# First RMS norm of a six-layer fp32 forward pass computed by channels, and turns moved ahead at stage boundaries

## The chip, the cores and the metric

One core of one Trainium2 chip. The metric is the device time of one execution in microseconds, the median of several runs. Engine names are those of the profile: PE is TensorE, DVE VectorE, ACT ScalarE, POOL GpSimd, SP SyncE (which here only issues loads and stores).

## What is computed

A model of two blocks over 256 tokens of width 1024, all in float32. The first block has two layers, each with a mixer (an RG-LRU, then gated linear attention) and a convolutional ffn; both are modulated by vectors that come from a conditioning vector c. The second has four layers, each ffn, attention mixer, ffn with layer norms (mixers: dsa, fox, mla, dsa). The change is in the first lines of the first block, and in the order of work where one stage of the second block ends and the next begins.

```python
c_act = jax.nn.silu(c)
mod = (c_act @ ada_w[i] + ada_b[i])[:, None, :]
sh_m, sc_m, gt_m, sh_f, sc_f, gt_f = jnp.split(mod, 6, axis=-1)
h = rmsnorm(x, norm_g[i, 0]) * (1.0 + sc_m) + sh_m
y = rglru_mixer(h, rg_w_in[j], ...)      # h @ w_in, conv4, gates, scan
...
x = layer_norm(ALPHA * x + 0.5 * swiglu(x, ffn1_w13[i], ffn1_w2[i]), ln_g[i, 0], ln_b[i, 0])
```

## The kernel before

The program is 16 stages (`STAGES`: rg, conv0, gla, conv1, ffn, dsa0, ffn, ffn, fox, ...), one after the other. Weights stream through the core once, in blocks `W[u]` of 128 x 2048 (1 MB). Blocks 0 to 7 are `ada_w` for the first shift and scale (even blocks shift, odd ones scale, two rows groups of 128 channels in each); block `u = h + 8` is weight unit h. A block lands in one of three buffers `raw`. For each unit ACT makes a high part `whi` (a copy rounded to fp32r, L1208, `highs`) and POOL the low part `wlo = raw - whi` (L2555); PE multiplies high by high, high by low and low by high. `raw[u]` is free once high and low part of its unit are made, and SP issues the block three further on then (`raw_block`, L2565). `NH = 4` units of high and low parts are held, so ACT may run four units ahead of PE.

The activations are needed with channels on the partitions. `turn` (L481) transposes a normed half of the tokens, 128 x 128 at a time, into PSUM (`acc`); ACT copies it to the high half of `hT` (`turned`, L1249) and DVE makes the low half (L1900, `low_of`). In stage n's first products PE waits for both (`turned_ready`).

The start before: PE sums the shift vector out of the even blocks (L1173), DVE the scale vector out of the odd ones (L2515), PE adds the latter over partitions and spreads it to all of them (`vector_sum`, L496). DVE then scales and shifts x row by row (`first_norm`, L1867 and L1871), token half by token half, PE turns it, and the first unit (`chan`, L514) begins. POOL holds back the low part of unit 1 until that norm is done (`quiet`, L2546).

The other modulation vectors are summed out of `ada_w` in 80 "pieces" (0.5 MB each, `piece(n)`, L1782) on DVE beside the work of the first stages; in the first stage DVE does pieces 0 to 23 between the steps of the RG-LRU: pieces 0 to 3, then for each of four channel groups the convolution (L2080), a piece and a low part. The gates (L731) take banks of PSUM that the sigmoids (L1420) free, and ACT comes to the sigmoids after the last convolution. On SP, blocks and pieces are issued in one fixed order: pieces 0 to 2 behind unit 2, pieces 3 to 5 behind block 12 (unit 4).

At a boundary of the second block DVE and ACT do the layer norm of token half 0 while PE still sums half 1; `turn(n + 1, 0)` is called when some matmuls of half 1 are left (`early`: 4 in an ffn's `close`, 8 in an attention stage), so that its copies are made beside them. `between` does the second half's turn inside the next stage's first product, when 6 matmuls of its half 0 are left. ACT's order there is `boundary` (L1255).

## Time and profile before

| | us |
|---|---|
| runs | 2697.21, 2698.54, 2702.05 (median 2698.54) |
| the profiled execution | 2696.43 |
| its span | 2694.6 |
| PE busy | 2627.7 (98% of the span) |
| DVE, ACT, POOL busy | 996.8, 1384.1, 1991.0 |
| mean granted PE clock | 0.993 |

The span is one execution as the hardware profiler saw it; the profiled execution's own time is 1.8 us longer than its span. Busy shares are averages over stages with different limits. PE is idle for 67 us of the span.

### The profile page before, as it was taken

The numbers are of one execution on the slowest core, as the hardware profiler recorded it, in microseconds if no ns is written. First come the engines' busy times: TensorE is split into PE (matmuls) and PEld (weight loads), VectorE is DVE, ScalarE is ACT, GpSimd is POOL, SyncE is SP. The second block draws the span as 40 slices with busy tenths as digits, with TensorE's granted clock in tenths as the row PEclk, the third lists the DMA queues.
The fourth block names the chain that finished last, engine by engine and source line by source line (L and its number), as shares of the span: only waits on it lengthen the run. The fifth ranks groups of instructions, "written<-read, shape, count | busy, mean of one in ns | idle before, by whom it ended". The sixth has DMA issues, their size and how long they took to land.

```text
span 2694.6 us, 35998 instructions
## 1 busy us (share of the span) xinstructions
PE 2627.7 (98%) x15016; PEld 2265.7 (84%) x15016; DVE 996.8 (37%) x1698; ACT 1384.1 (51%) x1650; POOL 1991.0 (74%) x486
## 2 busy tenths in 40 slices
PE   7999999999999999999999999999999999999998
PEld 4889987899888788888888888888888888878887
DVE  5868866533212461121124311212541121245212
ACT  3754554655545555454454544544554454455543
POOL 3767775887887748878874687887658878774885
PEclk8999999999999999999999999999999999999999
DMA  8869843655554526546553455555435555553553
GB/s 330 305 229 361 322 164 110 220 211 176 207 194 162 203 94 219 188 175 215 188 199 130 157 192 196 189 190 184 158 125 193 196 189 189 186 188 110 203 188 110
DMA packets 80389, 521.76 MB, mean 194 GB/s; under 512 B 8908, under 2 KB 9292, under 8 KB 24420
## 3 DMA queue, kind: packets, MB, share of 16 engines
q1 hardware_dynamic: 72884, 492.72, 50.8%
q10 hardware_dynamic: 7344, 26.74, 2.5%
q8 instruction: 119, 1.95, 0.3%
q14 instruction: 42, 0.34, 0.0%
HBM read 518.38 MB, written 1.05 MB: 193 GB/s over the span
## 4 chain that ended last, share of the span: by engine, by line
PE 87%; DVE 6%; ACT 3%; DMA 2%; POOL 1%; issue 1%; SPq 0%; DVEq 0%; ACTq 0%
PE acc L562 17%; PE acc L605 15%; PE mb L539 11%; PE cb L539 11%; PE cb L514 10%; PE mb L541 6%; PE cb L541 6%; PE mb L657 2%; ACT whi L1208 1%; PE acc L894 1%; POOL wlo L2555 1%; DMA raw<-in_w 1%; DMA AR<-in_a 1%; PE acc L514 1%; DVE hT L1900 1%; PE mb L879 1%
## 5 line engine op out<-in xcount | busy, mean ns | idle before, releaser
L2555 POOL TENSOR_TENSOR wlo<-raw,whi 128x2048 fp32r<-128x2048 f32 (+1 forms) x482 | 1990.8, 4145 | 680.2 <-ACT whi L1208 615.1
L1208 ACT ACTIVATE whi<-raw 128x2048 fp32r<-128x2048 f32 x428 | 818.7, 1915 | 583.2 <-PE cb L539 236.2
L562 PE MATMUL acc<-whi,ARR 128*128 128x512 f32 x1312 | 366.8, 392 | 0.0
L539 PE MATMUL mb<-hT,whi 128*128 128x512 f32 x1280 | 319.2, 392 | 0.5 <-DVE ARR L1900 0.2
L539 PE MATMUL cb<-hT,whi 128*128 128x512 f32 x1280 | 318.3, 391 | 0.0
L562 PEld LDWEIGHTS acc<-whi,ARR 128*128 128x128 f32 x1312 | 245.7, 188 | 52.9 <-issue 2.9
L514 PE MATMUL cb<-hT,whi 128*128 128x256 f32 x1536 | 280.8, 285 | 0.0
L539 PEld LDWEIGHTS mb<-hT,whi 128*128 128x128 f32 x1280 | 234.8, 188 | 48.5 <-issue 3.6
L539 PEld LDWEIGHTS cb<-hT,whi 128*128 128x128 f32 x1280 | 235.4, 188 | 45.3
L605 PE MATMUL acc<-whi,hT 128*128 128x512 f32 (+2 forms) x960 | 258.6, 380 | 9.9 <-DVE hT L1900 6.6
L1969 DVE TENSOR_TENSOR cb<-cb,AR 128x512 f32<-128x512 f32 x80 | 56.0, 700 | 553.0 <-ACT AR L1216 552.9
L514 PEld LDWEIGHTS cb<-hT,whi 128*128 128x128 f32 x1536 | 241.8, 193 | 3.6 <-issue 2.0
L514 PE MATMUL cb<-hT,wlo 128*128 128x256 f32 x768 | 218.1, 284 | 0.0
L605 PEld LDWEIGHTS acc<-whi,hT 128*128 128x128 f32 x960 | 169.0, 188 | 45.2 <-issue 10.6
L562 PE MATMUL acc<-wlo,ARR 128*128 128x512 f32 x656 | 202.4, 390 | 0.0
L1969 DVE TENSOR_TENSOR mb<-mb,AR 128x512 f32<-128x512 f32 x80 | 56.0, 700 | 380.3 <-ACT AR L1216 380.3
L541 PEld LDWEIGHTS cb<-hT,wlo 128*128 128x128 f32 x1280 | 165.1, 191 | 6.2
L541 PE MATMUL cb<-hT,wlo 128*128 128x256 f32 x1280 | 169.5, 284 | 0.0
L541 PEld LDWEIGHTS mb<-hT,wlo 128*128 128x128 f32 x1280 | 164.1, 191 | 6.2
L541 PE MATMUL mb<-hT,wlo 128*128 128x256 f32 x1280 | 166.1, 283 | 0.0
L514 PEld LDWEIGHTS cb<-hT,wlo 128*128 128x128 f32 x768 | 148.0, 193 | 0.0
L562 PEld LDWEIGHTS acc<-wlo,ARR 128*128 128x128 f32 x656 | 123.2, 188 | 25.7
(336 smaller groups left out, 3342.9 us busy)
## 6 DMA issues: line engine op xcount, KB each, us to landing
raw<-in_w SPq DMA_DIRECT2D x436, 1024.0 KB, 4.8
AR<-in_a ACTq DMA_DIRECT2D x35, 512.0 KB, 6.3
AR<-in_a SPq DMA_DIRECT2D x29, 512.0 KB, 5.6
z<-in_a ACTq DMA_DIRECT2D x16, 512.0 KB, 6.9
gb<-in_lng SPq DMA_DIRECT2D x12, 512.0 KB, 5.7
gb<-in_lnb SPq DMA_DIRECT2D x12, 512.0 KB, 6.8
gb<-in_normg SPq DMA_DIRECT2D x8, 512.0 KB, 7.3
x<-in_x SPq DMA_DIRECT2D x1, 1024.0 KB, 8.4
```

The lines of the kernel that those rows point to most:

```text
L514: ins = pe.matmul(to[:, j * 256:j * 256 + 256], a[:, w], y[:, k, :], start=k == 0 and m == 0, stop=k == 7 and m == 2)
L539: ins = pe.matmul(to[j], wh[:, w], hT[:, k, :], start=k == 0, stop=j == 1 and k == 7)
L541: ins = pe.matmul(to[j][:, 0:256], wl[:, w], hTh[:, k, :], start=False, stop=j == 0 and k == 7)
L562: ins = pe.matmul(acc[:, 2 * t + c, 0:c1 - c0], xs[y], a[:, kk * width + c0:kk * width + c1], start=first and kk == 0 and m == 0, stop=las ...
L605: ins = pe.matmul(acc[:, 2 * t + c, at:at + c1 - c0], xs[y], a[:, kk * width + c0:kk * width + c1], start=opens and kk == 0 and m == 0, st ...
L657: ins = pe.matmul(to, y[:, k, tk], a[:, kk * 512:kk * 512 + 512], start=k == 0 and m == 0, stop=k == 7 and m == 2)
L879: ins = pe.transpose(to[:, m * 128:m * 128 + 128], s3[:, j, kt * 128:kt * 128 + 128], ident)
L894: ins = pe.matmul(to[:, hd % 8 * 64:hd % 8 * 64 + 64], PT[name][i % len(PT[name])][:, (j * (t + 1) + kt) * 128:(j * (t + 1) + kt) * 128 + ...
L1208: ac.activation(whi[i % NH][:, :], raw[u % NR][:, :], ACT.Copy).then_inc(*up(s_hi, ("hi", i)))
L1900: dv.tensor_tensor(dst, src, high.bitcast(F32), ALU.subtract).then_inc(*up(s_dv, *names))
L1969: dv.tensor_tensor(a, a, c3(tmp(1, i), 2), ALU.add).then_inc(*up(s_dv, *names))
L2555: po.tensor_tensor(wlo[i % NH][:, sl], raw[(i + NADA) % NR][:, sl], whi[i % NH][:, sl].bitcast(F32), ALU.subtract).then_inc(*up(s_lo, *([( ...
```

## The change

The first norm is done by channels. DVE sums both vectors, shift and scale, out of all eight `ada` blocks, each of which now has a place of its own (three in `raw`, four in the arena AR, one in z), so SP issues them all at once, with x behind the first two. ACT scales the rows of x by the inverse root alone (into `gb`), PE turns them during the sums (`first_turns`), and then adds both sums over partitions with the vector as the stationary operand, which leaves a value per channel (16 products of one column). DVE applies scale and shift per channel in PSUM (`first_modulation`), pair of channel groups by pair; `first_chan` computes unit 0 pair by pair, all products with the high weights first and those with the low ones after, so that it begins without the low part. Piece 0 stands between DVE's sums and the modulation, pieces 0 to 2 are issued behind unit 0, softplus's long part comes after the modulation, and POOL's low part of unit 1 no longer waits for the norm.

At the boundaries: `early` 4 becomes 8 in an ffn's `close` and 8 becomes 16 in an attention stage; `between` comes at 10 left for narrow products (dsa's index part, mla's latents); and before an attention stage ACT makes the next high part ahead of the second norm.

```diff
@@ -225,14 +225,16 @@
-    if v < 2:
-        return adscale[:, half * 512:half * 512 + 512]
     if v in (8, 9, 10):
...
 shift_row = AR[:, 12288:13312]
-adscale = AR[:, 0:1024]
+adscale, adshift = AR[:, 0:1024], AR[:, 11264:12288]
+nought = AR[:, 12288:12800]
+ada = [raw[u][:, :] for u in range(NR)] + [AR[:, 1024 + 2048 * i:3072 + 2048 * i] for i in range(4)]
+ada += [z[:, :, :].rearrange("p a b -> p (a b)")]
@@ -613,7 +624,7 @@
                             ins.then_inc(*up(s_mm, *names))
-                        if between and t == 0 and left[0] == 6:
+                        if between and t == 0 and left[0] == (6 if width == 1024 else 10):
                             between()
@@ -628,7 +639,7 @@
-        early = [(4 if n > 3 else 0, lambda: turn(n + 1, 0))] if n + 1 < LAST else []
+        early = [(8 if n > 3 else 0, lambda: turn(n + 1, 0))] if n + 1 < LAST else []
         rows_units(kss, lh, ll, ready, ("sum", n), last=True,
@@ -711,10 +722,28 @@
+    def first_chan(key):
+        h = block[0]
+        block[0] += 1
+        wh, wl = whi[h % NH], wlo[h % NH]
+        to = view(key)
+        for late in range(2):
+            q.wait_ge(*on("lo" if late else "hi", h))
+            for k in range(8):
+                pair_ready(k // 2)
+                for j in range(2):
+                    w = slice(k * 256 + j * 128, k * 256 + j * 128 + 128)
+                    for a, y in ((wl, hTh),) if late else ((wh, hTh), (wh, hTl)):
+                        ins = pe.matmul(to[:, j * 256:j * 256 + 256], a[:, w], y[:, k, :],
+                                        start=False, stop=late == 1 and k == 7 and j == 1)
+        ins.then_inc(*up(s_mm, ("unit", h), ("full", key)))
+        hook(h)
     def rglru(n):
-        turn(n, 1)
         for j in range(4):
-            chan(("rgx", j), ("acc", j), n)
+            (first_chan(("rgx", j)) if j == 0 else chan(("rgx", j), ("acc", j), n))
@@ -934,7 +963,7 @@
                    beside=beside, every=max(1, 46 // len(rest)), at_half=beside,
-                   early=[(8, lambda: turn(n + 1, 0))] if n + 1 < LAST else [])
+                   early=[(16, lambda: turn(n + 1, 0))] if n + 1 < LAST else [])
@@ -1163,25 +1192,29 @@
-    to = [claim(("mb", 0), ("vec", 0, 0)), claim(("cb", 0), ("vec", 0, 1))]
...
+    def first_turns():
+        for i in range(4):
+            to = claim(("acc", i), ("turn", 0, i))
+            for t in range(2):
+                q.wait_ge(*on("normed", 0, t))
+            for k in (2 * i, 2 * i + 1):
+                for t in range(2):
+                    c = k % 2 * 256 + t * 128
+                    ins = pe.transpose(to[:, c:c + 128], gb[t][:, k * 128:k * 128 + 128], ident)
+            ins.then_inc(*up(s_mm, ("full", ("turn", 0, i))))
+    q.wait_ge(*on("nought"))
+    to = claim(("mb", 0), ("rgx", 0))
+    pe.matmul(to, nought[:, 0:128], nought, start=True, stop=False)
     q.wait_ge(*on("c0"))
...
+    first_turns()
+    for i, (key, src) in enumerate((("shift", adshift), ("scale", adscale))):
+        to = claim(("cb", i), (key,))
+        q.wait_ge(*on("added", i))
+        for c in range(8):
+            ins = pe.matmul(to[:, c:c + 1], src[:, c * 128:c * 128 + 128], ones[:, 0:1], start=True, stop=True)
+        ins.then_inc(*up(s_mm, ("full", (key,))))
     for n, name in enumerate(STAGES):
@@ -1231,7 +1264,7 @@
             names = [("free", (("sum", b - 1), t))] if b else []
-            ac.activation(acc_t(t), x[:, t, :], ACT.Square, accum_out=ss).then_inc(*up(s_ac, *names))
+            ac.activation(acc_t(t) if b else gb[t][:, :], x[:, t, :], ACT.Square, accum_out=ss).then_inc(*up(s_ac, *names))
             q.wait_ge(*now(s_ac))
@@ -1277,6 +1310,8 @@
                         turned(b, 0)
+                        if STAGES[b] != "ffn":
+                            highs(h - 1 + NH)
@@ -1393,7 +1428,10 @@
         h = FIRST[n]
-        second(n)
+        for i in range(4):
+            q.wait_ge(*on("modulated", i))
+            copy(hTh[:, 2 * i:2 * i + 2, :], c3(acc[:, i, :], 2), ("hTh", 0, i))
+        highs(h - 1 + NH)
         warm(ACT.Sigmoid)
@@ -1743,8 +1781,10 @@
         norm(0, t)
-    highs(1)
-    turned(0, 0)
+    for t in range(2):
+        q.wait_ge(*on("rooted", t))
+        copy(gb[t][:, :], x[:, t, :], ("normed", 0, t), scale=small(f"rs{t}", 1))
+    highs(0)
     for n, name in enumerate(STAGES):
@@ -1856,20 +1896,38 @@
         s = small(f"rs{t}", 1)
-        q.wait_ge(*on("x", 0, t))
         q.wait_ge(*on("root", 0, t))
-        dv.reciprocal(s, s).then_inc(*up(s_dv))
...
+        dv.reciprocal(s, s).then_inc(*up(s_dv, ("rooted", t)))
+    def first_modulation():
+        shift8, scale8 = small("shift8", 8), small("scale8", 8)
+        q.wait_ge(*on("full", ("shift",)))
+        dv.tensor_tensor(shift8, cb[0][:, 0:8], pvc("adb", 0, 8), ALU.add).then_inc(*up(s_dv, ("free", ("shift",))))
+        q.wait_ge(*on("full", ("scale",)))
+        dv.tensor_tensor(scale8, cb[1][:, 0:8], pvc("adb", 8, 8), ALU.add).then_inc(*up(s_dv, ("free", ("scale",))))
+        chain()
+        dv.scalar_tensor_tensor(out=scale8, in0=scale8, scalar=1.0, in1=pvc("ng", 0, 8), op0=ALU.add,
+                                op1=ALU.mult).then_inc(*up(s_dv))
+        chain()
+        def modulated(i):
+            q.wait_ge(*on("full", ("turn", 0, i)))
+            for k in (2 * i, 2 * i + 1):
+                at = acc[:, i, k % 2 * 256:k % 2 * 256 + 256]
+                dv.tensor_scalar(at, at, scale8[:, k:k + 1], shift8[:, k:k + 1], ALU.mult, ALU.add).then_inc(
+                    *up(s_dv, *([("modulated", i)] if k % 2 else [])))
+        def low(i):
+            q.wait_ge(*on("hTh", 0, i))
+            low_of(hTl[:, 2 * i:2 * i + 2, :], c3(acc[:, i, :], 2), hTh[:, 2 * i:2 * i + 2, :], ("hTl", 0, i),
+                   ("free", ("turn", 0, i)))
+        modulated(0)
+        for i in range(1, 4):
+            modulated(i)
+            low(i - 1)
+        low(3)
@@ -2053,14 +2109,13 @@
     def rglru(n):
-        turned(n, 1)
-        todo = iter(range(24))
+        todo = iter(range(1, 24))
...
-        some(4)
+        some(3)
         for j in range(4):
@@ -2503,31 +2558,28 @@
     dv.memset(ep5, 1e-5).then_inc(*up(s_dv, ("eps",)))
+    softplus_begin()
+    dv.memset(nought, 0.0).then_inc(*up(s_dv, ("nought",)))
+    q.wait_ge(*on("cact"))
+    for u in range(NADA):
+        v, to = u % 2, (adshift, adscale)[u % 2]
+        q.wait_ge(*on("ada", u))
+        for k in (u - v, u - v + 1):
+            src = ada[u][:, (k % 2) * 1024:(k % 2) * 1024 + 1024]
+            if k:
+                chain()
+                dv.scalar_tensor_tensor(out=to, in0=src, scalar=c8[:, k:k + 1], in1=to, op0=ALU.mult,
+                                        op1=ALU.add).then_inc(
+                    *up(s_dv, *([("adaused", u)] if k % 2 else []), *([("added", v)] if k == 7 else [])))
+            else:
+                dv.tensor_scalar(to, src, c8[:, k:k + 1], None, ALU.mult).then_inc(*up(s_dv))
+        if u == 4:
+            first_norm(0)
+            first_norm(1)
+    piece(0)
+    first_modulation()
     softplus()
-    q.wait_ge(*on("cact"))
-    for k in range(8):
...
-    for half in range(2):
-        vector_half(0, half)
-    boundary(0)
     for n, name in enumerate(STAGES):
@@ -2543,7 +2595,7 @@
-    quiet = {FIRST[b] + 2 if b else 1: b for b in range(LAST) if b < 5 or not in_psum(b, 1)}
+    quiet = {FIRST[b] + 2: b for b in range(1, LAST) if b < 5 or not in_psum(b, 1)}
@@ -2563,17 +2615,19 @@
     def raw_block(u):
-        if u >= NR:
-            i = u - NR - NADA
-            if i < 0:
-                q.wait_ge(*on("adaused", u - NR))
-            else:
-                q.wait_ge(*on("hi", i))
-                q.wait_ge(*on("lo", i))
+        i = u - NR - NADA
+        if i < 0:
+            q.wait_ge(*on("adaused", u % NR))
+        else:
+            q.wait_ge(*on("hi", i))
+            q.wait_ge(*on("lo", i))
         sp.dma_start(raw[u % NR][:, :], W[u, :, :]).then_inc(*up(s_raw[u % NR], ("raw", u), by=16))
+    def ada_block(u):
+        sp.dma_start(ada[u], W[u, :, :]).then_inc(*up(s_ada[u], ("ada", u), by=16))
     def row(r):
-        if r > 1:
+        if r > 2:
             q.wait_ge(*on("rowfree", r - 2))
@@ -2590,18 +2644,20 @@
     sp.dma_start(pv[:, :], pvd).then_inc(*up(s_pv, ("pv",), by=16))
-    raw_block(0)
-    raw_block(1)
+    ada_block(0)
+    ada_block(1)
+    sp.dma_start(x[:, :, :], xin.rearrange("(t p) d -> p t d", p=P)).then_inc(
+        *up(s_x, ("x", 0, 0), ("x", 0, 1), by=16))
     sp.dma_start(cn[:, 0:384], cnd[:, 0:384]).then_inc(*up(s_c0, ("c0",), by=16))
     sp.dma_start(adr, adab.rearrange("v (h d) -> (v h) d", h=2)).then_inc(*up(s_adr, ("adr",), by=16))
-    for u in range(2, NADA + NU):
+    for u in range(2, NADA):
+        ada_block(u)
+    for u in range(NADA, NADA + NU):
         raw_block(u)
         h = u - NADA
-        if u == 5:
-            sp.dma_start(x[:, :, :], xin.rearrange("(t p) d -> p t d", p=P)).then_inc(
-                *up(s_x, ("x", 0, 0), ("x", 0, 1), by=16))
-            row(0)
-        if h == 2:
+        if h == 0:
+            q.wait_ge(*on("adaused", 6))
+            q.wait_ge(*on("full", ("turn", 0, 3)))
             for n in range(NB):
```

The start on DVE. Here `AR<-raw,sm,AR` is a sum into shift or scale, `mb<-AR,sm` and the two behind it are a piece. Before, behind softplus:

```order
L2520 TENSOR_SCALAR AR<-raw,sm 128x1024
L2526 SCALAR_TENSOR_TENSOR AR<-cn,AR 24x512 x2
L2515 SCALAR_TENSOR_TENSOR AR<-raw,sm,AR 128x1024 x7
L1773 COPY AR<-mb 128x512
L1773 COPY AR<-cb 128x512
L1861 RECIPROCAL sm<-sm 128x1
L1777 SCALAR_TENSOR_TENSOR gb<-cb,gb 128x512
L1867 SCALAR_TENSOR_TENSOR z<-x,sm,gb 128x512
L1871 TENSOR_TENSOR z<-z,AR 128x512
```

and now, from the two inverse roots on:

```order
L1900 RECIPROCAL sm<-sm 128x1 x2
L2572 SCALAR_TENSOR_TENSOR AR<-AR,sm 128x1024 x4
L2572 SCALAR_TENSOR_TENSOR AR<-z,sm,AR 128x1024 x2
L1831 TENSOR_SCALAR mb<-AR,sm 128x512
L1836 SCALAR_TENSOR_TENSOR mb<-cn,mb 24x512
L1839 SCALAR_TENSOR_TENSOR mb<-AR,sm,mb 128x512
L1906 TENSOR_TENSOR sm<-cb,pv 128x8
L1908 TENSOR_TENSOR sm<-cb,pv 128x8
L1910 SCALAR_TENSOR_TENSOR sm<-sm,pv 128x8
L1918 TENSOR_SCALAR acc<-acc,sm 128x256 x4
L1958 TENSOR_TENSOR hT<-acc,hT 128x2x256
```

The row-wise norm is gone; a piece and the modulation by channels stand behind the last sum.

ACT at the entry into dsa0 (`whi<-raw` is a high part, `hT<-acc` the copies of a turned half, `z,sm<-acc,sm` the square of a norm). Before:

```order
L1208 ACTIVATE whi<-raw 128x2048 x2
L1216 ACTIVATE hT<-acc 128x4x128 x2
L1245 ACTIVATE z,sm<-acc,sm 128x1024
L1247 ACTIVATE sm<-sm 128x1
L1216 ACTIVATE hT<-acc 128x4x128 x2
L1208 ACTIVATE whi<-raw 128x2048
```

and now:

```order
L1241 ACTIVATE whi<-raw 128x2048 x2
L1249 ACTIVATE hT<-acc 128x4x128 x2
L1241 ACTIVATE whi<-raw 128x2048
L1278 ACTIVATE z,sm<-acc,sm 128x1024
L1280 ACTIVATE sm<-sm 128x1
L1249 ACTIVATE hT<-acc 128x4x128 x2
```

One high part has moved ahead of the second half's norm.

## Rows read from the trace of the kernel before

**Rows 1.** The page, part 4: the chain that ended last, by engine
```profile
PE 87%; DVE 6%; ACT 3%; DMA 2%; POOL 1%; issue 1%; SPq 0%; DVEq 0%; ACTq 0%
```

**Rows 2.** Waits of PE, whole span: line, waited for, us in total, times, longest
```profile
PE acc L605 <- DVE hT L1900: 6.6, 11, 1.1
PE acc L489 <- DVE x L1894: 5.6, 7, 0.9
```

**Rows 3.** Timeline of PE: start us, us, line, operation, [idle before <- releaser]
```profile
28.85 2.07 PE L1173 MATMUL mb<-raw,sm 128*128 128x512 f32 x2 [3.85 <-DMA raw<-in_w]
...
41.62 1.12 PE L489 MATMUL acc<-cn,z 128*128 128x128 f32 x4 [2.35 <-DVE z L1871]
...
48.72 0.77 PE L514 MATMUL acc<-hT,whi 128*128 128x256 f32 x2 [0.77 <-DVE hT L1900]
...
81.58 0.50 PE L731 MATMUL acc<-ARR,whi 128*128 128x256 f32 x2 [1.66 <-ACT AR L1420]
```

**Rows 4.** Timeline of DVE, first stage
```profile
31.32 2.61 DVE L2515 SCALAR_TENSOR_TENSOR AR<-raw,sm,AR 128x1024 f32<-128x1024 f32 x2 [6.64 <-DMA raw<-in_w]
...
39.17 1.67 DVE L1867 SCALAR_TENSOR_TENSOR z<-x,sm,gb 128x512 f32<-128x512 f32 x1
...
46.69 2.61 DVE L1900 TENSOR_TENSOR hT<-acc,hT 128x512 fp32r<-128x512 f32 x4
...
58.37 0.76 DVE L1799 SCALAR_TENSOR_TENSOR mb<-AR,sm,mb 128x512 f32<-128x512 f32 x1 [3.33 <-DMA AR<-in_a]
...
88.78 0.69 DVE L2093 TENSOR_TENSOR AR<-cb,AR 128x512 f32<-128x512 f32 x1 [0.40 <-ACT cb L1420]
```

**Rows 5.** Timelines of ACT, POOL and SP's queue, first stage
```profile
33.80 1.91 ACT L1208 ACTIVATE whi<-raw 128x2048 fp32r<-128x2048 f32 x1 [5.04 <-DMA raw<-in_w]
...
35.78 4.50 POOL L2555 TENSOR_TENSOR wlo<-raw,whi 128x2048 fp32r<-128x2048 f32 x1 [35.34 <-ACT whi L1208]
...
46.85 13.73 POOL L2555 TENSOR_TENSOR wlo<-raw,whi 128x2048 fp32r<-128x2048 f32 x3 [6.57 <-DVE z L1871]
...
51.49 0.33 SPq L2573 DMA_DIRECT2D raw<-in_w  x1
```

**Rows 6.** DMA in 40 slices of 0 to 34 us; below, weight blocks issued at 35
```profile
GB/s 0 0 204 289 405 434 434 434 395 393 397 424 395 48 0 77 145 424 453 424 434 386 463 424 434 357 443 400 386 280 381 414 424 424 443 424 424 424 366 0
...
DMA to landing us min/median/max: 4.8/5.9/7.0
```

**Rows 7.** Windows: us, busy (count) by engine, PEclk, DMA share, GB/s
```profile
28.85:34.40 5.55, 5.55 (x7) 2.45 (x8) 2.57 (x2) 0.60 (x1) 0.00 (x0) 0.50 0.76 320
...
81.58:87.74 6.16, 6.16 (x48) 5.95 (x49) 5.84 (x10) 4.52 (x12) 1.28 (x1) 1.00 0.65 219
```

**Rows 8.** Timelines about the entry into the first dsa stage
```profile
844.59 4.60 POOL L2555 TENSOR_TENSOR wlo<-raw,whi 128x2048 fp32r<-128x2048 f32 x1 [0.94 <-ACT whi L1208]
...
860.72 0.51 PE L605 MATMUL acc<-whi,hT 128*128 128x256 f32 x2 [0.70 <-DVE hT L1900]
...
862.03 1.12 ACT L1245 ACTIVATE z<-acc,sm 128x1024 f32<-128x1024 f32 x1 [2.25 <-DVE sm L1883]
...
864.66 1.28 DVE L1894 SCALAR_TENSOR_TENSOR x<-acc,sm,gb 128x1024 f32<-128x1024 f32 x1
...
869.10 0.51 PE L605 MATMUL acc<-whi,hT 128*128 128x256 f32 x2 [0.81 <-DVE sm L2366]
...
870.04 18.34 POOL L2555 TENSOR_TENSOR wlo<-raw,whi 128x2048 fp32r<-128x2048 f32 x4 [4.90 <-ACT whi L1208]
...
879.37 0.70 PE L605 MATMUL acc<-whi,hT 128*128 128x512 f32 x2 [0.83 <-POOL wlo L2555]
```

**Rows 9.** Timelines of PE and DVE between two ffn stages
```profile
1184.81 1.07 PE L605 MATMUL acc<-whi,ARR 128*128 128x512 f32 x4
...
1188.20 1.21 DVE L1880 SCALAR_TENSOR_TENSOR z<-x,acc 128x1024 f32<-128x1024 f32 x1
...
1192.87 1.06 PE L489 MATMUL acc<-cn,x 128*128 128x128 f32 x8 [0.68 <-DVE x L1894]
```

More of the change, by code:

```diff
@@ L247, in program @@
         s_raw = [sem(f"s_raw{i}") for i in range(NR)]
+        s_ada = [sem(f"s_ada{i}") for i in range(NADA)]
         s_gb = [sem(f"s_gb{i}") for i in range(2)]
@@ L485, in turn @@
                     to = claim(("acc", 2 * t + half), ("turn", b, t, half))
-                    q.wait_ge(*(on("normed", b, t, half) if b == 0 else on("normed", b, t)))
+                    q.wait_ge(*on("normed", b, t))
                     for j in range(4):
@@ L492, in vector_sum @@
             def vector_sum(v, half, at=None):
-                to = claim(at or bank("cb" if v < 2 else "mb"), ("vec", v, half))
+                to = claim(at or bank("mb"), ("vec", v, half))
                 q.wait_ge(*on("added", v, half))
@@ L509, in chan @@
                     for k in range(8):
-                        for t in range(2):
-                            turned_ready(b, t, k // 4)
+                        if b:
+                            for t in range(2):
+                                turned_ready(b, t, k // 4)
+                        else:
+                            pair_ready(k // 2)
                         w = slice(k * 256 + j * 128, k * 256 + j * 128 + 128)
@@ L1745, in scalar_program @@
                 norm(0, t)
-            highs(1)
-            turned(0, 0)
+            for t in range(2):
+                q.wait_ge(*on("rooted", t))
+                copy(gb[t][:, :], x[:, t, :], ("normed", 0, t), scale=small(f"rs{t}", 1))
+            highs(0)
             for n, name in enumerate(STAGES):
@@ L1858, in first_norm @@
                 s = small(f"rs{t}", 1)
-                q.wait_ge(*on("x", 0, t))
                 q.wait_ge(*on("root", 0, t))
-                dv.reciprocal(s, s).then_inc(*up(s_dv))
-                for half in range(2):
-                    sl = slice(half * 512, half * 512 + 512)
-                    if t == 0:
-                        vector_half(1, half)
-                    chain()
-                    dv.scalar_tensor_tensor(out=z[:, t, sl], in0=x[:, t, sl], scalar=s, in1=mod_row(1)[:, sl], op0=ALU.mult,
-                                            op1=ALU.mult).then_inc(
-                        *up(s_dv, *([("rowfree", 0)] if t and half else [])))
-                    chain()
-                    dv.tensor_tensor(z[:, t, sl], z[:, t, sl], mod_row(0)[:, sl], ALU.add).then_inc(
-                        *up(s_dv, ("normed", 0, t, half), *([("normed", 0, t)] if half else [])))
+                dv.reciprocal(s, s).then_inc(*up(s_dv, ("rooted", t)))
@@ L2024, in out_units, with softplus_begin @@
                 unit(h + 1)
-            def softplus():
-                lam, e1, s1, s2 = pvc("lam", 0, 8), small("lp1", 8), small("lp2", 8), small("lp3", 8)
+            def softplus_begin():
+                lam, e1 = pvc("lam", 0, 8), small("lp1", 8)
                 q.wait_ge(*on("pv"))
@@ L2031, in softplus @@
                     *up(s_dv, ("lam",)))
+            def softplus():
+                lam, e1, s1, s2 = pvc("lam", 0, 8), small("lp1", 8), small("lp2", 8), small("lp3", 8)
                 q.wait_ge(*on("elam"))
@@ L2528, in vector_program @@
-            for half in range(2):
-                vector_half(0, half)
-            boundary(0)
+            softplus_begin()
[16 more added lines that the diff above has]
+                    first_norm(1)
@@ L2752, in lay_out @@
     put("bal", ch(a["gla_b_alpha"][0]))
+    put("adb", np.concatenate([ch(v) for v in a["ada_b"].reshape(12, D)[0:2]], axis=1))
+    put("ng", ch(a["norm_g"][0, 0]))
     put("qn", ch(a["mla_q_norm_g_2"][0]))
```

59 lines of the change are left out of this document (12 added, 47 removed).

## The prediction

> **What bounds the kernel now.** I read the chain of waits first: 87% of it is TensorE [rows 1]. So the time is TensorE's matmuls at a fixed pace plus the stretches in which TensorE stands still, and a change pays only where it shortens those. TensorE's waits come next [rows 2]: apart from the first loads they are small and repeat at the stage boundaries, 11 waits for low parts of hT and 7 for the normed x. Then the timelines, engine by engine. The first real product starts at 48.72 us, so everything ahead of it is start-up. Later in the first stage TensorE waits 1.66 us at 81.58 for the sigmoids [rows 3]. VectorE is the reason, since the sigmoids follow its convolutions: it runs without a gap from 59.9 us, once a 3.33 us wait for piece 3 is over, until 88.78 [rows 4]. **The first stage is thus set by VectorE, and VectorE by the landing of piece 3.** SyncE issues piece 3 just behind weight block 12, which waits until GpSimd has made the low part of unit 1 and frees its buffer: the low parts begin at 46.85 (three in 13.73, 4.58 each), and block 12 is issued at 51.49 [rows 5].
>
> **The start, step by step.** *Loads.* Before, block 8 (unit 0) landed at 33.8 [rows 5]. The queue stood nearly empty for about 3.2 us (the slices with 48, 0, 77 and 145 GB/s), because blocks waited for three buffers; full slices move about 430 GB/s, 2.45 us a block [rows 6]. The change loads without waiting and drops one 0.5 MB row (1.2 us): 33.8 - 3.2 - 1.2 = 29.4, and bytes over rate (10.96 MB) give 28.8; I take 29. Block 2 lands six blocks before it, at 14.2.
> *Sums.* VectorE now does 16 sums of 1024 columns. From block 2 on there are 12, at 1.30 each (two take 2.61) [rows 4]; a block takes 2.6 and lands every 2.45, so VectorE is late: 14.2 + 12 x 1.30 + 0.4 (two reciprocals) = 30.2. The TensorE sums that go were beside the loads and give nothing of their own.
> *Turns.* The reciprocals stand behind block 4 (22.0 + 0.3). Two scaled copies on ScalarE are new in form; they touch 1024 columns, so half of a 1.91 high part each [rows 5]: 24.4. Sixteen turns at 0.28 each (four take 1.12) [rows 3]: 28.9, hidden behind the sums.
> *The transposing sums.* Sixteen one-column products are in no row. They load 128 columns of weights like a turn, so at most 0.28 each; the lower bound is nothing. The last eight follow the last sum: 30.2 + 2.2 = 32.4. Only they are on the path.
> *The piece.* SyncE sends piece 0 only after turn 3, at 28.9, and the queue is empty by then. A 1 MB block alone needs at least 4.8 us [rows 6], half of it 3.6: it lands at 32.5, later than the 32.4 for which VectorE waits anyway. Piece 0 is three operations like the 0.76 at 58.37 [rows 4], 2.4 with their gaps, and stands ahead of the modulation: 34.9. So of its price 2.4 us is on the path, where the words of the change would have it free; between 0 and 4 is possible.
> *Modulation.* Three tiny operations, 0.7. Eight scalings in place of 256 columns are in no row: the bounds are half of 0.76, the 512-column form [rows 4], and the 0.65 of a whole low part (four in 2.61) [rows 4]; I take 0.4. The last pair is ready after 8 x 0.4 and two low parts of 0.65: 34.9 + 0.7 + 3.2 + 1.3 = 40.1. ScalarE copies (0.6), then makes unit 1's high part (1.9): 42.6. GpSimd's low part: 47.2 [rows 5]. Block 12 is issued 4.2 us earlier than before, and piece 3, the convolutions and the sigmoids follow by the same 4.2.
> TensorE starts unit 0 near 38, at half clock, and ends it by 46 to 47; unit 1 waits for its low part at 47.2. That is about 9 us ahead of before, of which 5 are lost again: TensorE has 24 us of work up to the sigmoid wait (four times 48 matmuls of 256 columns, at most 6.16 each [rows 7]), reaches it at 71.2 and stands until 81.58 - 4.2 = 77.4. Softplus moves behind the modulation (about 3.3 us) and hides in the wait for piece 3. Pieces 1 to 3, rows 1 and 2 and blocks 9 to 12 keep their order on SyncE.
> *What the long wait costs.* Before, TensorE waited 1.66 and ran the next 48 matmuls in 6.16 at full clock [rows 7]. After a wait of 3.85 ended at 28.85 [rows 3], it ran 5.55 us at a granted clock of 0.50, which is 1.2 GHz [rows 7]. A wait of 6.2 should give the latter: 3 to 5.5 us at half clock lose 1.5 to 2.8, and VectorE already waited 0.40 for the last of these gates at 88.78 [rows 4], so it passes on. I take 2.0; none is the lower bound. **Net of the first stage: 4.2 - 2.0 = 2.2 us**, which then stays, since TensorE carries the chain afterwards.
>
> **The boundaries.** *Into attention (four).* The turn comes four matmuls sooner, 0.92 us (four take 1.07 with the tail of the last [rows 9]), more than the 0.70 waited at 860.72 [rows 8]; x was ready. But the second token half does not come sooner: the square at 862.03 starts by then anyway, since the high part now placed ahead of it (1.9, from the end of the sum at 860.72 - 0.70 = 860.0) ends at 861.9. x is ready at 864.66 + 1.28 = 865.94 as before [rows 8], and the second turn, now four matmuls and 0.70 sooner, is reached before that and waits about 0.8. What it gains is the stretch for which it stood ready behind x before, about 0.4 of the time to 869.10. At 879.37 the wait of 0.83 for GpSimd goes to near nothing, because its low part no longer starts at 870.04, behind a high part made after the second turn, but about five us sooner: 0.75. Both dsa stages: 2 x 1.15 = 2.3. In mla the first product is narrower and x comes well ahead of the second turn, so two waits like the 0.70 of 860.72 go: 1.4. In fox the second half waits for the same high part and the gained 0.70 comes back as a wait: 0. Sum 3.7.
> *Between ffns (three).* The norm started at 1188.20, behind the low parts, though the sum was full near 1187.7 (1184.81 and four matmuls, eight turns and four matmuls, some 0.95 each); now it starts with the sum, and of the 0.68 at 1192.87 [rows 9] 0.4 goes: 1.2. *Out of attention (four).* The turn had eight matmuls already; between 0 and 0.4 each, 0.2 taken: 0.8.
> **Sum: 2.2 + 3.7 + 1.2 + 0.8 = 7.9 us.** The profiled execution took 2696.43 us (span 2694.6), 2.1 under the median of the runs, 2698.54. 2696.4 - 7.9 = 2688.5; on the median, **2690.6**.
>
> **Rivals.** All times are on the median, and 0.2%, about what a measurement here can tell from none, is 5.4 us.
> *More comes through.* The clock stays full over the sigmoid wait: 4.2 + 5.7 = 9.9, 2688.6. With piece 0 landed in time too: 12, 2686.5. For it, a wait of 1.66 us cost no clock; against it, one of 3.85 did. Chance 0.16.
> *The moves at the boundaries shift waits and little more.* Each gained wait comes back at the next turn, as I expect for fox: half of 5.7, in all 5.0 or less, 2693.5. For it: both halves wait for the same norm chain. Chance 0.16.
> *GpSimd against VectorE.* The low part of unit 0 no longer waits for the norm. If it starts before VectorE's last sum, that sum waits it out. Beside GpSimd's 35.78 to 40.28 a scaling of 0.75 took 1.67 [rows 4, 5]. It would cost up to 4.5: 7.9 - 4.5, 2695.1. Against it: the high part ends at 29 + 1.9 = 30.9, and the last sum starts at 28.9, a margin of 2. Chance 0.06. The Trainium skill, SBUF — State Buffer, Who interferes with whom, has this as a rule that speaks against dropping that wait: VectorE instructions with two SBUF inputs and GpSimd instructions that read SBUF block each other for a whole instruction. By that rule the trace's 1.67 is a wait for GpSimd's end, and it roughly agrees, as only 0.56 us of it lie behind 40.28.
> *Slower.* At the four entries ScalarE's high part now stands ahead of the square of the second norm. If its block lands late, the norm, the turn and TensorE wait one for one. It begins to cost when the block lands after 860.1; it is issued when the low part before it ends, at 844.59 + 4.60 = 849.2 [rows 8], and 4.8 to 7.0 us bring it to 856 at the latest [rows 6]. Four entries at 3.3 us each beyond the 4 spare would turn 7.9 gained into 5.4 lost, 2704. Chance 0.03.
> *It does not do what it says.* The first product starts ten us sooner, and nothing of it reaches the end, because the VectorE chain does not move (piece 0 late by 4 more): 5.7 - 2, 2694.8. Chance 0.04.
>
> **How the numbers follow.** The forecast has 0.55. Faster is the forecast, the first rival and a little of the second: 0.74. Same: most of the second, the third, the fifth and the lower edge of the forecast: 0.23. Slower 0.03. The range: below, piece 0 free and full clock with 1.5 more from the boundaries and 0.5 of scatter, 2684.5; above, no gain from the first stage and 3 from the boundaries, 2695.5. The dearer rivals stay out.
>
> **What would show it.** Right: the last sum ends near 30, TensorE's first product of unit 0 starts near 38, VectorE waits for piece 0 near 32 and for piece 3 near 50 to 54, TensorE stands about 6 us near 71 to 77 for the sigmoids and then shows a granted clock of 0.5; low-part waits at 860 are gone, with a wait for x at the next turn; at 1192 a wait of 0.2 to 0.3. Wrong: a first-stage end that comes less than 1 or more than 5 us earlier, a VectorE sum much over 1.3, a ScalarE high part that waits for a load at an attention entry.

## The result, and the profile after

| | before | changed |
|---|---|---|
| median of the runs, us | 2700.09 (11 runs, 2696.45 to 2706.0) | 2706.66 (11 runs, 2702.37 to 2709.45) |
| profiled execution, us | 2696.43 | 2706.76 |
| its span, us | 2694.6 | 2705.0 |

The ratio is 1.0021, 95% interval 1.0012 to 1.003: the changed kernel is **slower by 6.6 us**, where 7.9 less was forecast. The profiled execution of before lay 3.7 us under its median and that of the change on its median; the traces are thus 10.3 us apart, of which 6.6 are the change's by the medians.

The chain of waits of the changed kernel still belongs to TensorE (it was 87%, [rows 1]):

```profile
PE 86%; DVE 6%; ACT 4%; DMA 2%; POOL 1%; issue 1%; SPq 0%; DVEq 0%; ACTq 0%
```

TensorE's timeline of the changed kernel (start, length, idle time ahead and its releaser in brackets), to set against [rows 3]:

```profile
38.87 6.77 PE L739 MATMUL mb<-hT,whi 128*128 128x256 f32 x32 [4.44 <-ACT hT L1249]
48.39 0.47 PE L525 MATMUL acc<-hT,whi 128*128 128x256 f32 x2 [0.84 <-POOL wlo L2607]
71.32 2.07 PE L504 MATMUL mb<-AR,cn 128*128 128x512 f32 x2 [11.19 <-DVE cb L2135]
89.87 0.58 PE L760 MATMUL acc<-ARR,whi 128*128 128x256 f32 x1 [3.22 <-ACT AR L1458]
150.80 2.05 PE L504 MATMUL mb<-AR,cn 128*128 128x512 f32 x2 [7.16 <-DVE AR L1846]
```

The first product starts at 38.87, nearly ten us sooner than 48.72, as forecast. Then TensorE stands for 11.19 us at 71.32 for a convolution (L2135), and the sigmoid wait ends at 89.87, not at 77.4. At the end of the stage it stands 7.16 for a vector sum. VectorE's timeline shows what came between; against [rows 4]:

```profile
28.43 2.60 DVE L2572 SCALAR_TENSOR_TENSOR AR<-z,sm,AR 128x1024 f32<-128x1024 f32 x2
31.89 0.75 DVE L1831 TENSOR_SCALAR mb<-AR,sm 128x512 f32<-128x512 f32 x1 [0.85 <-DMA AR<-in_a]
...
41.05 1.44 DVE L1958 TENSOR_TENSOR hT<-acc,hT 128x512 fp32r<-128x512 f32 x2
...
43.46 18.89 DVE L2100 SCALAR_TENSOR_TENSOR sm<-sm 128x8 f32<-128x8 f32 x7
...
68.11 1.90 DVE L2135 SCALAR_TENSOR_TENSOR AR<-mb,pv,AR 128x255 f32<-128x255 f32 x4
```

Seven operations on eight columns are 18.89 us "busy". Line 2100 is softplus's polynomial, one operation per term, each on the result of the last. In the kernel before the same seven stand at 6 us, while GpSimd has nothing to do:

```profile
6.17 1.38 DVE L2044 SCALAR_TENSOR_TENSOR sm<-sm 128x8 f32<-128x8 f32 x7
```

GpSimd's timeline of the changed kernel shows what runs beside them now, four low parts without a gap, 4.57 us each [rows 5]:

```profile
43.65 18.27 POOL L2607 TENSOR_TENSOR wlo<-raw,whi 128x2048 fp32r<-128x2048 f32 x4 [7.48 <-ACT whi L1241]
```

The first convolution starts at 68.11; before it was 59.8, and the forecast's 4.2 less would have been 55.6:

```profile
59.82 1.90 DVE L2080 SCALAR_TENSOR_TENSOR AR<-acc,pv,AR 128x255 f32<-128x255 f32 x4
```

The boundaries gave back only 3.2 of this: the changed trace is 13.56 us late at 364.49 (350.93 before) and no later when the second block begins, and 10.35 late at the last exit from attention. Before, then changed:

```profile
350.93 1.06 PE L489 MATMUL acc<-cn,z 128*128 128x128 f32 x8 [0.83 <-DVE z L1853]
...
2506.77 1.06 PE L489 MATMUL acc<-cn,x 128*128 128x128 f32 x8 [0.87 <-DVE x L1894]
```

```profile
364.49 1.06 PE L497 MATMUL acc<-cn,z 128*128 128x128 f32 x8 [0.84 <-DVE z L1893]
...
2517.12 1.07 PE L497 MATMUL acc<-cn,x 128*128 128x128 f32 x8 [0.68 <-DVE x L1952]
```

### The profile page after: what moved, and what is told of

Same layout as the page of the kernel before. It is cut to its first block, busy times and chain, and to the rows that moved or that the text cites. A ratio compares the mean times of both kernels' runs of the same rounds, so it can differ in the third digit from the quotient of the medians.

```text
span 2705.0 us, 36002 instructions
## 1 busy us (share of the span) xinstructions
PE 2613.7 (97%) x15010; PEld 2265.8 (84%) x15010; DVE 1016.3 (38%) x1704; ACT 1385.7 (51%) x1652; POOL 1990.8 (74%) x486
## 4 chain that ended last, share of the span: by engine, by line
PE 86%; DVE 6%; ACT 4%; DMA 2%; POOL 1%; issue 1%; SPq 0%; DVEq 0%; ACTq 0%
PE acc L573 17%; PE acc L616 15%; PE mb L550 10%; PE cb L525 10%; PE cb L550 10%; PE mb L552 5%; PE cb L552 5%; PE mb L668 2%; ACT whi L1241 2%; PE acc L525 1%; DMA raw<-in_w 1%; PE acc L923 1%; DVE hT L1958 1%; PE acc L497 1%; PE mb L908 1%; PE cb L668 1%
```

## Theory and rivals

**Theory: the shared port.** A VectorE operation that reads two SBUF tiles can't run beside a GpSimd operation that reads SBUF; one of the two waits until the other has ended. The chained operations of softplus slip in one at a time where one low part ends and the next begins. The first of the seven starts at 43.46, ahead of the first low part (43.65); four wait for a low part each; two run behind the last (61.92): 0.2 + 4 x 4.57 + 0.4 = 18.9. Rivals: late loads of pieces hold VectorE and softplus stands in their shadow; the moved boundaries cost the time; the new first norm does.

## Experiments

Each ratio is that of the medians to the kernel before, run beside it (2699.7 to 2700.3).

**1. Softplus ahead.** The changed kernel, softplus's long part at the start again.

```
             softplus_begin()
+            softplus()
             dv.memset(nought, 0.0)...
...
             first_modulation()
-            softplus()
```

> The changed kernel with softplus's long part at the program's start again, as in the kernel before. Theory (the shared port): where the changed kernel has it, softplus's 15 small chained operations that read two SBUF tiles each lie beside GpSimd's four back-to-back low parts (43.65 to 61.92) and wait for them; the seven of one group took 18.9 us there and 1.38 us in the kernel before at 6 us. At the start GpSimd has nothing to do, so the seven take 1.4 to 2 us, the first convolution starts at 50 to 57 us instead of 68.1, the 11.19 us wait of TensorE at 71 for mb0's vector sum is gone, and the DVE wait of 7.2 us at 150 falls with it; of the 17 us that VectorE gets back 8 to 14 reach the end (less about 2 for a clock that then runs at half speed elsewhere): 2692 to 2698 us, faster than the changed kernel by 0.3 to 0.5%. Rival 1 (late pieces of weights hold VectorE, softplus only stands in their shadow): the convolutions start at 66 or later, 2704 to 2707. Rival 2 (the moved boundaries cost the time): unchanged, 2706.

2694.59 us (12 runs), ratio to before 0.9982 (0.9972 to 0.9992): 12.1 us under the changed kernel. Its VectorE timeline:

```profile
6.17 1.38 DVE L2100 SCALAR_TENSOR_TENSOR sm<-sm 128x8 f32<-128x8 f32 x7
...
54.44 0.76 DVE L1839 SCALAR_TENSOR_TENSOR mb<-AR,sm,mb 128x512 f32<-128x512 f32 x1 [8.56 <-DMA AR<-in_a]
55.23 0.75 DVE L1846 SCALAR_TENSOR_TENSOR AR<-AR,sm,mb 128x512 f32<-128x512 f32 x1
55.89 1.90 DVE L2135 SCALAR_TENSOR_TENSOR AR<-mb,pv,AR 128x255 f32<-128x255 f32 x4
```

The convolutions start at 55.89, on the forecast's 55.6, 12.2 us ahead of 68.11, and the medians are 12.1 us apart: softplus's place accounts for more than the 6.6 us that the change lost, and the rival of the late pieces falls. That 12.2 and 12.1 agree so closely is in part luck. The two traces are 12.3 us apart at 352.22 and 364.49 but 8.7 at the end (spans 2696.3 and 2705.0), because this one lost time later, part of it from 352 to 370, where its granted clock was 0.71 (0.81 in the changed kernel's like stretch). The wait for piece 3 in which softplus was to hide is real, 8.56 us. Of my own expectation here one part was wrong: TensorE's wait at the stage's end did not shrink (6.48, at 137.73). More on it below.

**2. One operand in PSUM.** Softplus stays where the change puts it, and only the tile of the square that it multiplies by (`s2`) lies elsewhere.

```
-lam, e1, s1, s2 = pvc("lam", 0, 8), small("lp1", 8), small("lp2", 8), small("lp3", 8)
+lam, e1, s1, s2 = pvc("lam", 0, 8), small("lp1", 8), small("lp2", 8), cb[0][:, 256:264]
```

> The changed kernel with softplus where it is, but its square s2 in PSUM instead of SBUF, so the seven chained operations of the polynomial read one SBUF tile and one of PSUM; three others still read two of SBUF. Theory (only an operation with two SBUF inputs waits for GpSimd): the group of seven falls from 18.9 us to about 1.4 to 3 us although GpSimd's low parts still run beside it; the remaining operations with two SBUF inputs may wait for one low part each (4.6 us); the convolutions start at 52 to 62; 2693 to 2702 us. Rival (every VectorE operation on SBUF, or every small one, is held while GpSimd is busy, or something else than the operands holds it): the seven take 15 to 19 us as before, 2706 us.

2694.64 us (10 runs), 0.9978 (0.9969 to 0.9987). VectorE's timeline, then GpSimd's:

```profile
43.52 1.35 DVE L2100 SCALAR_TENSOR_TENSOR sm<-sm,cb 128x8 f32<-128x8 f32 x7
44.90 3.43 DVE L2102 SCALAR_TENSOR_TENSOR sm<-sm 128x8 f32<-128x8 f32 x1
48.37 0.17 DVE L2104 TENSOR_SCALAR cb<-pv 128x8 f32<-128x8 f32 x1
48.57 0.16 DVE L2106 SCALAR_TENSOR_TENSOR sm<-sm,cb 128x8 f32<-128x8 f32 x1
48.77 4.14 DVE L2108 TENSOR_SCALAR sm<-sm 128x8 f32<-128x8 f32 x1
```

```profile
43.71 18.32 POOL L2607 TENSOR_TENSOR wlo<-raw,whi 128x2048 fp32r<-128x2048 f32 x4 [7.49 <-ACT whi L1241]
```

GpSimd runs as before, and the seven take 1.35 us in place of 18.89. The one behind them, with both inputs in SBUF, takes 3.43 and ends at 48.33; the first low part ended near 43.71 + 4.58 = 48.29. So it is the second SBUF operand that makes such an operation wait for GpSimd: the theory is shown. Line 2108 adds something: it reads a single SBUF tile and still took 4.14, to the next end of a low part (52.87). The convolutions start at 57.86 here, 2.0 us later than in experiment 1, and the medians are the same (2694.64, 2694.59): two microseconds at this place don't show in the time.

**3. The port in the kernel before.** Softplus's long part is moved behind VectorE's part of the old first norm, and nothing else.

```
-            softplus()
+            softplus_begin()
...
             boundary(0)
+            softplus()
```

> The kernel before, with only softplus's long part moved behind VectorE's part of the first norm (about 49 us), where GpSimd's low parts run back to back from 46.85 to 60.6 (3 of them, then more with gaps). Theory (the shared port): the seven chained operations of line 2044, 1.38 us in the kernel before at 6 us, take 10 to 16 us here, in steps of a low part (4.6 us); the first convolution, at 59.8 in the kernel before, starts at 66 to 75, the first stage's last pieces land 5 to 12 us later, and the run is at 2704 to 2712 us. Rival (the new first norm's own pieces and loads hold softplus, not its place beside GpSimd): the seven take under 3 us, and the run is within 2 us of the kernel before.

2714.07 us (4 runs), 1.005 (1.0034 to 1.0067): 13.8 us slower. VectorE, then GpSimd:

```profile
48.32 3.52 DVE L2037 TENSOR_SCALAR sm<-sm 128x8 f32<-128x8 f32 x1
51.87 0.20 DVE L2039 RECIPROCAL sm<-sm 128x8 f32<-128x8 f32 x1
52.10 4.18 DVE L2041 TENSOR_TENSOR sm<-sm 128x8 f32<-128x8 f32 x1
56.32 4.42 DVE L2043 TENSOR_TENSOR sm<-sm 128x8 f32<-128x8 f32 x1
60.77 0.17 DVE L2045 TENSOR_SCALAR sm<-sm 128x8 f32<-128x8 f32 x1
60.98 1.38 DVE L2048 SCALAR_TENSOR_TENSOR sm<-sm 128x8 f32<-128x8 f32 x7
```

```profile
47.28 13.42 POOL L2560 TENSOR_TENSOR wlo<-raw,whi 128x2048 fp32r<-128x2048 f32 x3 [6.57 <-DVE z L1871]
```

The size of the wait came as the theory had it, 3.52 + 4.18 + 4.42 = 12.1 us in steps that end with low parts (51.75, 56.23, 60.70), but in operations ahead of the seven: GpSimd was done when these came, and they took 1.38, which my expectation had as one of the rival's two signs. The two with 4.18 and 4.42 read two SBUF operands (line 2043 the same tile twice), the one with 3.52 a single tile. The same lines that are dear here cost 0.17 at 42 us in the changed kernel, a moment before its low parts begin, so it is the neighbour that counts. The price fell on the tokens: the last low parts of hT stood behind softplus in VectorE's order, and TensorE waited 15.62 us for them, so the time, 2714.07, is above the 2704 to 2712 that I expected:

```profile
63.99 0.77 PE L514 MATMUL acc<-hT,whi 128*128 128x256 f32 x2 [15.62 <-DVE hT L1900]
```

**4. Boundaries alone, first norm alone.** The kernel before with only the moves at the boundaries (between() at 10 matmuls, the turn at 8 and at 16, the high part ahead); and experiment 1's kernel with these undone.

> The kernel before with only the moves at the boundaries (turns and high parts ahead), the first norm as it was. Theory: the trace of the changed kernel gave back 3.2 us between the first and the last boundary, so this runs 2.5 to 4 us under the kernel before (0.9985 to 0.999, near 2697). What the prediction had: 5.7 us. Rival (the moved boundaries only shift waits): within 1 us of the kernel before. Rival (they cost time, and the loss of the whole change is theirs): 2703 or more.

> The new first norm with softplus at the start, and every boundary as in the kernel before. Theory: the first norm is worth what the first experiment has over the boundaries alone, 1 to 4 us under the kernel before (the prediction had 2.2 for it); so 2696 to 2699. The first stage's end is set by transfers: its last piece lands at 132 to 136 us as in the kernel before (135.6), though the convolutions start 4 us sooner. Rival (nothing of the first norm reaches the end): within 0.7 us of the kernel before. Rival (the whole 4 us do): 2695 or less.

Boundaries: 2695.48 us (12 runs), 0.9984 (0.9976 to 0.9993). First norm: 2696.89 us (12 runs), 0.999 (0.998 to 0.9999). Both parts gain, 4.3 and 3.4 us, with 2 to 3 us of uncertainty each; experiment 1, which has both, gained 5.2 in its median, which that uncertainty allows. The rival that the boundaries or the new norm cost the time falls. In the trace of the first norm alone, ScalarE issues the first of the stage's last three pieces at 120.97 us (124.55 before) and the 3.6 us persist, 143.65 for 147.21 at the next stage's first product. I had expected the stage's last piece to be used as before (135.57); it was used near 132.2.

**5. Exits back.** In the traces with the turn at 16 matmuls left (changed, experiments 1 and 2, boundaries alone), each exit from attention has a new wait of TensorE for hT. The changed kernel's TensorE, then ScalarE, then VectorE at the first exit:

```profile
1014.59 0.47 PE L668 MATMUL mb<-whi,hT 128*128 128x512 f32 x1 [0.65 <-DVE hT L1958]
1019.63 1.06 PE L497 MATMUL acc<-cn,x 128*128 128x128 f32 x8 [0.68 <-DVE x L1952]
```

```profile
1011.32 1.92 ACT L1241 ACTIVATE whi<-raw 128x2048 fp32r<-128x2048 f32 x1 [1.70 <-PE acc L616]
1013.14 1.06 ACT L1249 ACTIVATE hT<-acc 128x512 fp32r<-128x512 f32 x2
```

```profile
1014.95 1.21 DVE L1938 SCALAR_TENSOR_TENSOR z<-x,acc 128x1024 f32<-128x1024 f32 x1
```

The turn now stands ahead of matmuls that end the sum's third unit. Their end releases a buffer to ScalarE's high part, and the copies of the turned half stand behind that high part: they start at 1013.14, VectorE's low parts and then its second norm (1014.95) follow. So the sooner turn makes the copies later: they start 35.41 us behind the last wait inside the attention stage (977.73), where in the kernel before it is 34.49 (1000.02 against 965.53). Experiment 1's kernel with the 16 put back to 8:

```
-                           early=[(16, lambda: turn(n + 1, 0))] if n + 1 < LAST else [])
+                           early=[(8, lambda: turn(n + 1, 0))] if n + 1 < LAST else [])
```

> The first experiment's kernel with the turn on the way out of the four attention stages back at 8 matmuls left instead of 16. Theory: with 16 left the next stage's copies wait behind ScalarE's high part and the exit costs 0.45 us more than in the kernel before, four times, so this is 1.5 to 2 us under the first experiment, and the 0.65 us waits of TensorE for hT at 1014, 1517, 1999 and 2512 are gone. Rival (the exit's waits are made good later, off the path): the same as the first experiment within 0.5 us.

**2689.02 us** (5 runs, 2687.81 to 2693.27), 0.9959 (0.9947 to 0.9971): 10.8 us under the kernel before. The waits of 0.65 are gone. From a wait inside each attention stage (the same one in every trace) to the wait for x behind its exit it takes 41.22, 48.93, 49.12 and 42.01 us, as in the kernel before (41.20, 48.93, 49.08, 42.05); the changed kernel took 0.70, 0.18, 0.69 and 0.69 more than that. That is 2.3 us in all, where I expected 1.5 to 2. The medians of experiments 1 and 5 are 5.6 apart. The rest has no cause in the edit that I can show: their traces are already 6.3 us apart at 352.22 and 345.92, where the two programs have not differed yet, so single executions scatter by that much.

**6. Copies ahead of the high part.** The other remedy: keep the 16 and let ScalarE copy first.

```
                         if t == 0:
+                            if STAGES[b - 1] != "ffn":
+                                turned(b, 0)
                             highs(h - 2 + NH)
-                            if b < LAST:
+                            if b < LAST and STAGES[b - 1] == "ffn":
                                 turned(b, 0)
```

> The first experiment's kernel (the turn on the way out of attention at 16 matmuls left), but ScalarE copies the turned half ahead of the high part of unit h-2 there. Theory: the copies then start as soon as the turn is done, the wait of TensorE for hT at the four exits (0.65 us) goes, and the exits cost 0.5 to 0.9 us less each than in the first experiment: 2 to 3.5 us under it, level with the fourth experiment or up to 1 us under it. Rival (the exit is set by the second norm's row, which does not depend on the copies): the wait for x grows by what the one for hT loses, and the time is the first experiment's within 0.7 us. Rival (the high part, now later, holds GpSimd's low part): a new wait for whi or wlo of 0.5 us or more behind each exit.

2713.23 us (6 runs), 1.0048 (1.0032 to 1.0063): a miss, 18.6 us over experiment 1, by the last of the rivals that I had named, and far beyond its size. TensorE, ScalarE, GpSimd and VectorE at the first exit:

```profile
1002.80 0.77 PE L668 MATMUL mb<-whi,hT 128*128 128x512 f32 x1 [3.58 <-issue]
```

```profile
996.16 5.51 ACT L1241 ACTIVATE whi<-raw 128x2048 fp32r<-128x2048 f32 x3
```

```profile
998.16 10.04 POOL L2609 TENSOR_TENSOR wlo<-raw,whi 128x2048 fp32r<-128x2048 f32 x2 [32.12 <-ACT whi L1241]
```

```profile
1000.72 3.07 DVE L1948 SCALAR_TENSOR_TENSOR x<-z,sm,gb 128x1024 f32<-128x1024 f32 x1
...
1003.90 5.39 DVE L1954 SCALAR_TENSOR_TENSOR x<-x,sm,gb 128x1024 f32<-128x1024 f32 x1
```

The call I had taken for one high part makes three there (5.51 us). Held back behind the copies, they hold GpSimd's low parts: TensorE's wait of 3.58 ends at 1002.80, when the first of the two must have ended (998.16 + about 4.6). The low parts now lie on the second norm: an operation of 1.28 us takes 5.39, and the pair itself takes 10.04 where it took 9.16 in experiment 1. The port again, on full-sized operations, and with a wait on both sides.

**7. The end of the first stage.** Its last piece was used at times up to 4 us apart in traces whose programs were alike up to there (136.04 in experiment 1, 132.25 in experiment 5), and the next stage's first product starts 6 us apart (148.47, 142.29). Three kernels on experiment 5's: pieces 3 to 5 loaded a unit sooner; pieces 13 to 16, or 21 to 23, cut to an eighth (the first in SyncE's piece(), the last likewise in ScalarE's load(), where m < 24). The two with cut pieces leave a part of the computation out.

```
-    for n, h in zip(range(NB, 21), (4, 4, 4, 5, ...
+    for n, h in zip(range(NB, 21), (3, 3, 3, 5, ...
```

```
+    cut = 64 if n in (13, 14, 15, 16) else 512
-    sp.dma_start(rows_of(n), A2[n, :, :, :])
+    sp.dma_start(rows_of(n)[:, :, 0:cut], A2[n, :, :, 0:cut])
```

> The fourth experiment's kernel (softplus ahead, exits back) with pieces 3, 4 and 5 issued behind the weights of unit 3 instead of unit 4, so at 36.7 us instead of 48.8. Theory: piece 3 then lands at 42 to 44 instead of 54.4 and VectorE's wait of 8.7 us for it is gone; the convolutions start at 47 to 50 instead of 55.9; the transfer engines are busy over 0.8 of 45 to 60 us instead of 0.72 and the first stage's last pieces land 1 to 4 us sooner (128 to 132): 1 to 3 us under the fourth experiment, 2686 to 2689. Rival (the last pieces are set by how the queue's bytes are laid out later, not by the total): they land at 132 to 136, and the time is the fourth experiment's within 1 us.

> The fourth experiment's kernel (softplus ahead, exits back) with pieces 13 to 16 of the modulation's weights cut to an eighth: 1.8 MB less in the first stage. Part of the computation is left out (those weights are stale). Theory A (the first stage's end follows the bytes moved before it): 1.8 MB at 320 KB per us are 5.5 us, so the last piece is used at 126 to 129 us instead of 132.3 to 136.0, and the run is at 2683 to 2686. Theory B (the last three pieces go from ScalarE's queue when its order comes to them, at 121 us, and are used 10.4 to 15.5 us behind that, whatever was moved before): issued at 120.5 to 121.5, the last used at 131 to 136, and the time is the fourth experiment's 2689 within 2 us.

> The fourth experiment's kernel with pieces 21, 22 and 23, the last of the first stage, cut to an eighth. Part of the computation is left out (those weights are stale). Theory B: they still go at 121 to 124.5 us but land sooner, the last is used at 126 to 130 us, TensorE's wait for the vector sum behind it falls from 2.97 (6.48 in the first experiment, 7.16 in the changed kernel) to under 1, and the run is 2.5 to 5 us under the fourth experiment's 2689, at 2684 to 2687, with less spread between runs. Theory A (what is set is the bytes before): 1.3 MB less are 4 us and give about the same, so this run alone does not part A from B, the one before does. Rival C (the stage's end hangs on VectorE's own work behind the pieces): the last used at 130 or later, time unchanged.

| kernel | us (runs) | first of the last three pieces issued | last piece used | between |
|---|---|---|---|---|
| before | 2700.09 (11) | 124.55 | 135.57 | 11.0 |
| changed | 2706.66 (11) | 133.62 | 149.12 | 15.5 |
| experiment 1 | 2694.59 (12) | 121.58 | 136.04 | 14.5 |
| experiment 5 | 2689.02 (5) | 121.28 | 132.25 | 11.0 |
| pieces 3 to 5 sooner | 2689.26 (6) | 117.90 | 130.87 | 13.0 |
| 13 to 16 short | 2690.57 (6) | 120.49 | 132.45 | 12.0 |
| 21 to 23 short | 2685.67 (4) | 121.56 | 132.1 | 10.5 |

Experiment 5's timelines of ScalarE's queue and of VectorE show the two ends:

```profile
121.28 0.39 ACTq L1330 DMA_DIRECT2D AR<-in_a  x1
```

```profile
132.25 0.75 DVE L1839 SCALAR_TENSOR_TENSOR mb<-AR,sm,mb 128x512 f32<-128x512 f32 x1 [0.70 <-DMA AR<-in_a]
```

With 1.8 MB less to move ahead of them, the three loads were issued at 120.49 (121.28 in experiment 5) and the last piece was used at 132.45: in this trace the stage's end does not follow the bytes ahead of it, and theory A of the expectation falls. It follows the moment at which ScalarE's order comes to those three loads, plus 11.0 to 15.5 us where they are whole (the five traces that the table leaves out lie at 11.2 to 12.9). Cutting these very pieces gave 3.3 us in the median and runs only 3.0 us apart, but the last was still used at 132.1, not at 126 to 130 as I had expected; so their landing is not all of it, and VectorE's own order may be the rest, which was not tried. Loading pieces 3 to 5 sooner did what it should at its place (piece 3's operation at 46.03 in place of 54.51, convolutions at 49.28 in place of 55.9) and brought the three loads forward by 3.4 us, of which 1.4 were left at the last piece and nothing in the median.

## Why the prediction was wrong

- **The step that failed:** "Softplus moves behind the modulation (about 3.3 us) and hides in the wait for piece 3". The wait was there (8.56 us in experiment 1), but softplus was given the length that it has beside an idle GpSimd. Beside four low parts it took 20.8 us (42.41 to 63.24); less the 8.6 of its cover, that delayed the convolutions by 12.2, and the time by 12.1 between the medians. The prediction itself had GpSimd's low part of unit 1 end at 47.2, and so begin at 42.6, where softplus was to stand.
- **The rival had the mechanism and the wrong place.** "GpSimd against VectorE" asked only about the last sum, which was clear as forecast (it ended at 31.0, GpSimd's first low part began at 31.66), and gave it 0.06. The Trainium skill, "SBUF — State Buffer", "Who interferes with whom", states the rule for every VectorE instruction with two SBUF inputs; the traces agree (1.35 against 18.89 us), and it should have been held against each such operation from 31 to 65 us. The same section says that tensor_scalar can enter a mode that contends too, where its operands meet that mode's conditions, which is how I read the 4.14 us of line 2108; no run here shows the mode.
- **The rest of the start came close.** Forecast and measured: the last sum ends 30.2, 31.0; turns done 28.9, 28.5; piece 0 lands 32.5, used 31.89; first product 38, 38.87; last pair 40.1, 42.5. The transposing sums are a term that was too small: the eight behind the last sum, 2.2 us "at most", took 3.34 and ended at 34.4, not 32.4, at a granted clock of 0.54 (in experiment 1 they ended 4.5 us behind the last sum, at 1.00, so the clock is not all of it). So piece 0 was nearly free (it fills that wait) where 2.4 were charged. The four slices in which the queue "stood nearly empty" hold 2.9 idle us by their own numbers, not 3.2; that gives block 8 at 29.7, where ScalarE used it (29.67). A second small loss is the port's too: line 1910, an operation on eight columns like those of 0.17 us beside it, took 1.52 and ended at 36.19, with the low part that ended at 36.16.
- **The clock.** In the trace of the first norm alone TensorE waited 3.22 us at 77.31 (6.2 forecast; 1.10 and 0.26 had been waited for convolutions before), and 48 matmuls then took 7.42 us instead of 6.16, with a granted clock of 0.65 in 80 to 83 us: 1.3 lost where 2.0 were charged. The first norm alone was worth 3.4 us in its median (3.6 by its trace), with 2.6 of uncertainty, where 2.2 was forecast. The changed kernel paid the clock three times: 0.50 from 71.32 to 75.4, from 89.87 to 92.5 and from 150.8 to 154, behind its waits of 11.19, 3.22 and 7.16 us.
- **The boundaries, by the same stretches in both traces** (before and changed). Into attention: dsa 1.39 and 1.35 (1.15 forecast each), mla 1.57 (1.4), fox 0.0 (0): 4.3 for 3.7. Between ffns: 0.22, 0.52 and 0.44: 1.2 for 1.2. Out of attention: 2.3 **lost** where "between 0 and 0.4 each, 0.2 taken" had 0.8 gained. The lower end of that range should have been below nothing: I had not looked at what the matmuls that the turn is moved past release, and what stands behind the released one.
- **Together:** without softplus, and with the exits as before, the steps held: 3.6 + 3.2 + 2.3 = 9.1 us by the traces, 10.8 us measured (ratio 0.9959, so 11 with 3 either way), 7.9 forecast, 7.1 of it without the exits.

## What to carry to other kernels

Before moving a VectorE operation into a wait, look at what GpSimd does in that stretch, not only at whether VectorE is free: beside back-to-back GpSimd work each operation with two SBUF inputs cost up to a whole GpSimd instruction here, however small it was, and a chain of tiny ones is the worst case. In a profile this shows as a duration, not as a wait: compare the mean of one form at two places, and put one operand into PSUM, or the chain where GpSimd rests. When a step on one engine is moved past others, ask what those released, and what stands behind the released work on its engine.

## What was not expected, and what stays open

- The size did not matter: an operation on 128x8 elements waited as long (4.18, 4.42 us for 0.17) as one on 128x1024 (5.39 for 1.28). Each wait ended with a GpSimd instruction, so the chain passed one operation per GpSimd instruction.
- A TENSOR_SCALAR from SBUF to SBUF with 8 columns waited too (3.52, 4.14), while RECIPROCAL (0.20 at 51.87 in experiment 3), TENSOR_SCALAR into PSUM (0.17) and every form with a PSUM input (convolutions, pieces) did not. That the tensor_scalar's mode is the reason was not tried.
- The last three pieces of the first stage, where they are whole, are used 11.0 to 15.5 us after their issue, while weight blocks are in flight. The changed kernel's trace has the longest, 4.5 us more than the kernel before. I take it for scatter, since experiment 1's trace has 14.5 and experiment 5, the same program up to there, has 11.0, but it wasn't settled. Nor was how much of the 5.6 us between experiments 1 and 5 is the exits; their traces show 2.3.
